# Gathering each expert's two vectors as two transfers of 4096-byte rows instead of one of 8192

## The chip, the cores and the metric

One Trainium2 chip, of which this kernel uses one core. The metric is the device time of one execution in microseconds (us); lower is better. The core's engines are TensorE (PE, matrix products), VectorE (DVE), ScalarE (ACT), GpSimd (POOL) and SyncE (SP, which issues plain transfers). Sixteen DMA engines move data between HBM and the on-chip memory (SBUF).

## What is computed

One inference step of a decoder layer for 512 prompt tokens (with 16 meta tokens ahead of them) and 8 sample tokens, model width 1024, all in fp32: a normalisation, two token mixers (an SSD and a GLA), their gates and output projection, and then a channel mixer called PEER. The change lies in the channel mixer alone:

```python
def block(xb):
    qh = (xb @ w_q).reshape(PEER_BLOCK, PEER_HEADS, 2, PEER_DQ // 2)
    scores = jnp.einsum('thcd,chkd->thck', qh, sub_keys)
    sv, si = lax.top_k(scores, PEER_TOPK)
    cand = sv[:, :, 0, :, None] + sv[:, :, 1, None, :]        # 16 x 16 candidates
    cidx = si[:, :, 0, :, None] * PEER_N_KEYS + si[:, :, 1, None, :]
    best, pos = lax.top_k(cand, PEER_TOPK)
    idx = jnp.take_along_axis(cidx, pos, axis=-1)             # 16 of 16384 experts
    gate = jax.nn.softmax(best, axis=-1)
    hid = jax.nn.gelu(jnp.einsum('thkd,td->thk', expert_u[idx], xb))
    return jnp.einsum('thk,thkd->td', gate * hid, expert_v[idx])
```

Each token has 8 heads, and each head picks 16 experts out of 16384. An expert is one input vector u (1024 floats, dotted with the token) and one output vector v (1024 floats, added with a weight). So 520 tokens gather 520 x 8 x 16 pairs of vectors, 8192 bytes a pair.

## The kernel before

The stages run one after the other: stage_norm, stage_ssd, stage_gla, stage_post, stage_out and, last, stage_peer, which takes the second half of the time and holds the change. The host lays u and v of an expert side by side in one array `experts` of 16384 rows of 2048 floats.

stage_peer works in 33 units (`UNITS`). A prompt unit is one tile of 128 tokens and one head; one unit in the middle holds the samples, with 64 rows (8 tokens x 8 heads). The order is tiles 0 and 1 alternating over the eight heads, the samples, then tiles 2 and 3 alternating. A unit has 16 slots, one for each chosen expert, so there are 528 slots. A slot goes through all engines in this order:

- POOL issues one indirect DMA (L1650) that gathers 128 rows of 8192 bytes, one expert for each token, into a row buffer. There are 8 buffers (`RING`), and 4 more (`MORE`, carved from hnT and query_w) once the queries of all heads are done (`peer_row`). POOL waits for `used`, PE's signal that the buffer's last user is through, before it issues.
- DVE waits for `row_here` and takes the dot product of the u half with the token's vector (L1778).
- ACT, for two slots at a time, applies gelu (L1819), multiplies with the gate (L1822) and writes a diagonal 128 x 128 matrix with the weights (L1829). There are 6 such matrices (`DIAGS`).
- PE waits for `diag_done` and multiplies the diagonal matrix with the v half (L1922), which adds weight times v into two PSUM banks. Its last product of a slot counts up `used`.

Between the dots, DVE carries out in small steps the choice of experts for the unit two ahead (`choose`): maxima, their places, and at the end the index list `idx` (L1732) and the gates (L1734). POOL waits for all of a unit's steps (`CHOICE_STEPS`) before its first gather. In the first half of the stage PE also computes the queries (L1882) and scores (L1892) of the heads to come, at fixed slots (`QUERY_AT`, `SCORES_AT`). `finish` adds a finished tile to the residual, normalises it and hands it to SP.

Of the kernel before, what the change touches and what calls it, by code (L numbers as in the profile page):

```python
# [29 lines left out]
U32 = mybir.dt.uint32  # L30

P = 128
# [1501 lines left out]

def stage_peer(nc, k):
    PAIR, DIAGS = 2, 6
    CHOICE_STEPS = 26

    QUERY_AT = {2: (0, 0), 6: (0, 1), 11: (1, 0), 15: (1, 1)}
    SCORES_AT = 24  # L1540
# [5 lines left out]
    with ExitStack() as ctx:  # L1546
# [5 lines left out]
        wf = sb("wf", [P, D])  # L1552
        hnb = sb("hnb", [P, 3, D])
        x1b = sb("x1b", [P, 2, D])
        idx = sb("idx", [P, NSLOTS], U32)
        gates = sb("gates", [P, NSLOTS])
        sc = sb("sc", [P, TILES * EH, 2 * NKEYS])
        ssc = sb("ssc", [SROWS, 2 * NKEYS])
# [23 lines left out]
        esum = sb("esum", [P, 1])  # L1582
        ins_here, dot_done, diag_done, used = map(sem, ("ins_here", "dot_done", "diag_done", "used"))
        x1_here, hn_here = ([sem(f"{what}_here{j}") for j in range(2)] for what in ("x1", "hn"))
        row_here = [sem(f"row_here{j}") for j in range(RING + MORE)]
        choice, exp_done, hn_rep, hn_rep_done = map(sem, ("choice", "exp_done", "hn_rep", "hn_rep_done"))
        fin_done, fsq_done, fmean, froot, finv, out_ready, out_done = map(
            sem, ("fin_done", "fsq_done", "fmean", "froot", "finv", "out_ready", "out_done"))
# [49 lines left out]
        @block.gpsimd  # L1638
        def _(pool):
            for n in range(len(UNITS)):  # L1640
                m = rows_in(n)
                pool.wait_ge(choice, (n + 1) * CHOICE_STEPS)
                for s in range(SLOTS):
                    slot = n * SLOTS + s
                    row, before = peer_row(slot)
                    if before >= 0:
                        pool.wait_ge(used, before + 1)
                    elif slot >= RING:
                        pool.wait_ge(computed, 3 * EH)
                    nc.gpsimd.indirect_dma_start(row_of(row)[0:m, :], None, k.dram["experts"],  # L1650
                                                 bass.IndirectOffsetOnAxis(idx[0:m, slot:slot + 1], 0)).then_inc(row_here[row], 16)

        @block.vector
        def _(dve):
            def choose(n):
# [73 lines left out]
                dve.wait_ge(exp_done, n + 1)  # L1729
                step(nc.vector.reciprocal(esum[0:m], esum[0:m]))  # L1730
                after(23)
                step(nc.vector.scalar_tensor_tensor(idx[0:m, cols], pick[0:m, 0, :], float(NKEYS), pick[0:m, 1, :], ALU.mult, ALU.add))  # L1732
                after(24)
                step(nc.vector.tensor_scalar(gates[0:m, cols], ex[0:m], esum[0:m], None, ALU.mult))  # L1734
                assert count[0] == CHOICE_STEPS, count[0]
# [27 lines left out]
            for n, (tile, h) in enumerate(UNITS):  # L1763
# [9 lines left out]
                for s in range(SLOTS):  # L1773
                    slot = n * SLOTS + s
                    row = peer_row(slot)[0]
                    dve.wait_ge(row_here[row], 16 * peer_use(slot))
                    u = row_of(row)[0:m, 0:D]
                    nc.vector.tensor_tensor_reduce(out=u, in0=u, in1=hn, scale=1.0, scalar=0.0, op0=ALU.mult, op1=ALU.add,  # L1778
                                                   accum_out=hid[0:m, n % 2, s:s + 1]).then_inc(dot_done, 1)
                    next(ahead, None)  # L1780
                    if s in FINISH_AT:
                        next(ending, None)
                    if n == SAMPLE_UNIT - 2 and s == SLOTS - 1:
                        dve.wait_ge(hn_rep, 1)
                        for half, b in enumerate(REP):
                            last = nc.vector.tensor_copy(hnb[0:SROWS, 2, half * 512:half * 512 + 512], ps[b][0:SROWS, :])
                        last.then_inc(hn_rep_done, 1)
# [84 lines left out]
        def _(pe):  # L1872
# [29 lines left out]
            for n, (tile, h) in enumerate(UNITS):  # L1902
# [10 lines left out]
                for s in range(SLOTS):  # L1913
# [4 lines left out]
                        scores(head)  # L1918
                    pe.wait_ge(diag_done, slot + 1)
                    row = peer_row(slot)[0]  # L1920
                    for half, b in enumerate(ACC[tile]):
                        last = nc.tensor.matmul(ps[b][0:width, :], diag[0:m, slot % DIAGS, 0:width],  # L1922
                                                row_of(row)[0:m, D + half * 512:D + half * 512 + 512],
                                                start=s == 0 and h == 0, stop=s == SLOTS - 1 and (tile == "samples" or h == EH - 1))
# [170 lines left out]
```

## Time and profile before

| | |
|---|---|
| time before, median of 3 runs | 2672.04 us (2667.86 to 2681.26) |
| the profiled execution | 2675.15 us |
| its span in the profile | 2673.3 us |
| first gather issued | 1293.5 us after the span's start |
| PE, DVE, ACT, POOL busy, share of the span | 82%, 57%, 36%, 25% |
| moved by DMA in all, by the gathers | 693.45 MB, 545.29 MB |

The shares are means over the whole span, and the stages differ. What the change is worth has to be read in the last stage, from 1293.5 us on. POOL's busy time is the time in which it makes up gathers, not the time in which the data move.

### The profile page before, as it was taken

The page shows a single profiled execution, that of the slowest core. Times are in us where ns is not written, and L with a number is a line of the kernel's source. Part 1 is how long each engine was busy: PE and PEld are TensorE (multiplying, and loading weights), DVE is VectorE, ACT ScalarE, POOL GpSimd, SP SyncE. Part 2 cuts the span into 40 slices and gives each one's busy share as a digit, 9 for nine tenths or more (in the row PEclk, how much of TensorE's full clock was granted, in tenths as well). Part 3 has the DMA queues.
Part 4 walks back from the last instruction along what each step waited for, and adds up shares of the span by engine and source line. Part 5 has one row for each costly group of instructions (what it writes and reads, how often), then busy time and mean ns, then how long its engine had stood idle before and what let it go on. Part 6 is the DMA issues. An engine that isn't in the chain of part 4 may idle for free.

```text
span 2673.3 us, 28251 instructions
## 1 busy us (share of the span) xinstructions
PE 2200.9 (82%) x10089; PEld 1423.2 (53%) x10104; DVE 1531.4 (57%) x3228; ACT 954.5 (36%) x2458; POOL 655.1 (25%) x636
## 2 busy tenths in 40 slices
PE   5889987889788997978899998997769777777776
PEld 4868654766488997978544544442212222222222
DVE  3567673233356546533566666666656666666664
ACT  2545432222244444422233333333334333333333
POOL 0101120111100000000244443444424344434431
PEclk7999997999699999989999999999977999999999
DMA  2312312122244653553699999999999999999996
GB/s 73 110 61 70 115 68 79 33 67 84 71 134 141 183 148 106 180 199 112 274 420 421 421 421 421 419 421 421 421 255 403 422 421 421 421 421 421 421 422 254
DMA packets 200223, 693.45 MB, mean 259 GB/s; under 512 B 17569, under 2 KB 113377, under 8 KB 131346
## 3 DMA queue, kind: packets, MB, share of 16 engines
q0 software_dynamic: 75008, 545.29, 50.1%
q1 hardware_dynamic: 125074, 146.34, 17.4%
q8 instruction: 80, 1.31, 0.2%
q14 instruction: 61, 0.50, 0.1%
HBM read 670.71 MB, written 20.81 MB: 259 GB/s over the span
## 4 chain that ended last, share of the span: by engine, by line
DMA 31%; PE 15%; DVE 3%; ACT 2%; issue 1%; POOL 1%; another core or an unknown queue 0%; ACTq 0%; POOLq 0%; DVEq 0%
DMA p_rows<-in_experts,p_idx 25%; PE bank L1922 12%; DMA query_w<-in_experts,p_idx 5%; PE bank L1882 3%; DVE p_rows L1778 2%; ACT p_diag L1829 1%; POOL p_rows L1650 1%; ACT p_weight L1822 1%; PE bank L1892 1%; ACT p_gel L1819 0%; DVE query_w L1778 0%; ACT L1841 0%; ACT L1819 0%; ACT p_sc L1808 0%
## 5 line engine op out<-in xcount | busy, mean ns | idle before, releaser
L1922 PE MATMUL bank<-p_rows,p_diag 128*128 128x512 f32 (+1 forms) x1680 | 791.2, 618 | 203.4 <-ACT p_diag L1829 203.3
L1650 POOL DMA_INDIRECT p_rows<-in_experts,p_idx x420 | 443.8, 1057 | 1239.1 <-DVE p_tv L1678 607.2
L1778 DVE CUSTOM_DVE_ANT_0 p_rows<-p_rows,p_hnb 128x1024 f32<-128x1024 f32 (+1 forms) x420 | 514.7, 1225 | 376.3 <-DMA p_rows<-in_experts,p_idx 373.5
L1922 PEld LDWEIGHTS bank<-p_rows,p_diag 128*128 128x128 f32 (+1 forms) x1680 | 310.2, 192 | 666.2 <-issue 344.8
L160 PE MATMUL bank<-x_hi,w_hi 128*128 128x264 f32 (+2 forms) x1152 | 346.8, 301 | 56.3 <-DVE w_lo L154 51.0
L1819 ACT ACTIVATE p_gel<-p_hid 128x2 f32<-128x2 f32 (+1 forms) x264 | 53.8, 204 | 848.1 <-DVE p_hid L1778 847.6
L154 DVE TENSOR_TENSOR w_lo<-raw_w,w_hi 128x1024 fp32r<-128x1024 f32 x176 | 218.8, 1243 | 234.7 <-ACT w_hi L146 234.4
L161 PE MATMUL bank<-x_lo,w_hi 128*128 128x264 f32 (+2 forms) x1152 | 335.7, 291 | 0.0
L162 PE MATMUL bank<-x_hi,w_lo 128*128 128x264 f32 (+2 forms) x1152 | 334.8, 291 | 0.0
L160 PEld LDWEIGHTS bank<-x_hi,w_hi 128*128 128x128 f32 x1152 | 225.5, 196 | 64.6 <-DVE w_lo L154 49.0
L146 ACT CAST w_hi<-raw_w 128x1024 fp32r<-128x1024 f32 x176 | 184.1, 1046 | 136.8 <-PE bank L162 136.8
L161 PEld LDWEIGHTS bank<-x_lo,w_hi 128*128 128x128 f32 x1152 | 225.4, 196 | 0.9
L162 PEld LDWEIGHTS bank<-x_hi,w_lo 128*128 128x128 f32 x1152 | 225.2, 195 | 0.0
L1829 ACT ACTIVATE p_diag<-ident,p_weight 128x128 f32<-128x128 f32 x512 | 177.5, 394 | 8.3
L1922 PE MATMUL bank<-query_w,p_diag 128*128 128x512 f32 (+1 forms) x216 | 106.4, 638 | 33.7 <-ACT p_diag L1829 33.7
L1822 ACT ACTIVATE p_weight<-p_gel,p_gates 128x1 f32<-128x1 f32 (+1 forms) x528 | 126.6, 286 | 8.8
L1922 PE MATMUL bank<-hnT,p_diag 128*128 128x512 f32 (+1 forms) x216 | 102.9, 621 | 30.6 <-ACT p_diag L1829 30.6
L160 PE MATMUL bank<-w_hi,x_hi 128*128 128x256 f32 x352 | 102.9, 292 | 22.2 <-DVE x_lo L1456 19.2
L1882 PE MATMUL bank<-hnT,query_w 128*128 128x260 f32 x512 | 118.3, 387 | 2.0 <-ACT p_ssc_head L1812 1.5
L1882 PEld LDWEIGHTS bank<-hnT,query_w 128*128 128x128 f32 x512 | 98.3, 192 | 27.7 <-issue 13.8
L161 PE MATMUL bank<-w_lo,x_hi 128*128 128x256 f32 x352 | 100.8, 286 | 0.0
L162 PE MATMUL bank<-w_hi,x_lo 128*128 128x256 f32 x352 | 100.5, 286 | 0.0
(357 smaller groups left out, 3094.2 us busy)
## 6 DMA issues: line engine op xcount, KB each, us to landing
raw_w<-in_w_merge SPq DMA_DIRECT2D x80, 512.0 KB, 3.7
raw_w<-in_w_z SPq DMA_DIRECT2D x32, 512.0 KB, 4.2
raw_w<-in_w_ssd SPq DMA_DIRECT2D x24, 512.0 KB, 4.8
s_sst<-in_state_ssd SPq DMA_DIRECT2D x4, 2048.0 KB, 8.8
o_sssd<-s_sst SPq DMA_DIRECT2D x16, 512.0 KB, 2.6
raw_w<-in_w_gla SPq DMA_DIRECT2D x16, 512.0 KB, 4.4
raw_w<-in_w_g SPq DMA_DIRECT2D x16, 512.0 KB, 4.2
query_w<-in_w_query SPq DMA_DIRECT2D x8, 1024.0 KB, 9.2
```

The lines of the kernel that those rows point to most:

```text
L146: nc.scalar.copy(k.wh[:, n % 2, :], k.raw[:, n % PIECE_BUFS, :]).then_inc(k.round_done, 1)
L154: nc.vector.tensor_tensor(k.wl[:, n % 2, :], k.raw[:, n % PIECE_BUFS, :], k.wh[:, n % 2, :], ALU.subtract).then_inc(k.split_done, 1)
L160: nc.tensor.matmul(out, a_hi, b_hi, start=start, stop=False)
L161: nc.tensor.matmul(out, a_hi, b_lo, start=False, stop=False)
L162: return nc.tensor.matmul(out, a_lo, b_hi, start=False, stop=stop)
L1650: nc.gpsimd.indirect_dma_start(row_of(row)[0:m, :], None, k.dram["experts"], bass.IndirectOffsetOnAxis(idx[0:m, slot:slot + 1], 0)).then_i ...
L1778: nc.vector.tensor_tensor_reduce(out=u, in0=u, in1=hn, scale=1.0, scalar=0.0, op0=ALU.mult, op1=ALU.add, accum_out=hid[0:m, n % 2, s:s + 1 ...
L1819: k.alink(act, nc.scalar.activation(gel[0:m, par, two], hid[0:m, par, two], ACT.Gelu))
L1822: last = nc.scalar.activation(weight[0:m, par, s:s + 1], gel[0:m, par, s:s + 1], ACT.Copy, scale=gates[0:m, slot:slot + 1])
L1829: nc.scalar.activation(diag[0:m, slot % DIAGS, 0:width], to, ACT.Copy, scale=weight[0:m, par, s:s + 1]).then_inc(diag_done, 1)
L1882: last = nc.tensor.matmul(ps[Q[s][half]][:, 0:TOK // 2], w[:, kt, s * P:(s + 1) * P], k.hnT[:, kt, cols], start=kt == 0, stop=kt == KD - 1)
L1922: last = nc.tensor.matmul(ps[b][0:width, :], diag[0:m, slot % DIAGS, 0:width], row_of(row)[0:m, D + half * 512:D + half * 512 + 512], star ...
```

## The change

The experts' array is read as 32768 rows of 1024 floats; u of expert e is row 2e and v is row 2e + 1. Each slot's gather becomes two indirect DMAs, one for u and one for v, with an index list and a semaphore each. DVE waits for u alone; PE now waits for v before its products. The choice has two steps more: the index goes to a new tile `best`, and from it come the two lists. The bytes, the row buffers, their reuse and everything else stay.

```diff
@@ -1534,7 +1534,7 @@
 
 def stage_peer(nc, k):
     PAIR, DIAGS = 2, 6
-    CHOICE_STEPS = 26
+    CHOICE_STEPS = 28
 
     QUERY_AT = {2: (0, 0), 6: (0, 1), 11: (1, 0), 15: (1, 1)}
     SCORES_AT = 24
@@ -1552,7 +1552,8 @@
         wf = sb("wf", [P, D])
         hnb = sb("hnb", [P, 3, D])
         x1b = sb("x1b", [P, 2, D])
-        idx = sb("idx", [P, NSLOTS], U32)
+        idx = sb("idx", [P, 2, NSLOTS], U32)
+        best = sb("best", [P, TOPK])
         gates = sb("gates", [P, NSLOTS])
         sc = sb("sc", [P, TILES * EH, 2 * NKEYS])
         ssc = sb("ssc", [SROWS, 2 * NKEYS])
@@ -1582,7 +1583,7 @@
         esum = sb("esum", [P, 1])
         ins_here, dot_done, diag_done, used = map(sem, ("ins_here", "dot_done", "diag_done", "used"))
         x1_here, hn_here = ([sem(f"{what}_here{j}") for j in range(2)] for what in ("x1", "hn"))
-        row_here = [sem(f"row_here{j}") for j in range(RING + MORE)]
+        u_here, v_here = ([sem(f"{half}_here{j}") for j in range(RING + MORE)] for half in "uv")
         choice, exp_done, hn_rep, hn_rep_done = map(sem, ("choice", "exp_done", "hn_rep", "hn_rep_done"))
         fin_done, fsq_done, fmean, froot, finv, out_ready, out_done = map(
             sem, ("fin_done", "fsq_done", "fmean", "froot", "finv", "out_ready", "out_done"))
@@ -1647,8 +1648,10 @@
                         pool.wait_ge(used, before + 1)
                     elif slot >= RING:
                         pool.wait_ge(computed, 3 * EH)
-                    nc.gpsimd.indirect_dma_start(row_of(row)[0:m, :], None, k.dram["experts"],
-                                                 bass.IndirectOffsetOnAxis(idx[0:m, slot:slot + 1], 0)).then_inc(row_here[row], 16)
+                    for half, here in enumerate((u_here, v_here)):
+                        at = slice(half * D, half * D + D)
+                        nc.gpsimd.indirect_dma_start(row_of(row)[0:m, at], None, k.dram["experts"].rearrange("e (half d) -> (e half) d", half=2),
+                                                     bass.IndirectOffsetOnAxis(idx[0:m, half, slot:slot + 1], 0)).then_inc(here[row], 16)
 
         @block.vector
         def _(dve):
@@ -1729,7 +1732,10 @@
                 dve.wait_ge(exp_done, n + 1)
                 step(nc.vector.reciprocal(esum[0:m], esum[0:m]))
                 after(23)
-                step(nc.vector.scalar_tensor_tensor(idx[0:m, cols], pick[0:m, 0, :], float(NKEYS), pick[0:m, 1, :], ALU.mult, ALU.add))
+                step(nc.vector.scalar_tensor_tensor(best[0:m], pick[0:m, 0, :], float(NKEYS), pick[0:m, 1, :], ALU.mult, ALU.add))
+                after(25)
+                step(nc.vector.tensor_scalar(idx[0:m, 0, cols], best[0:m], 2.0, None, ALU.mult))
+                step(nc.vector.tensor_scalar(idx[0:m, 1, cols], best[0:m], 2.0, 1.0, ALU.mult, ALU.add))
                 after(24)
                 step(nc.vector.tensor_scalar(gates[0:m, cols], ex[0:m], esum[0:m], None, ALU.mult))
                 assert count[0] == CHOICE_STEPS, count[0]
@@ -1773,7 +1779,7 @@
                 for s in range(SLOTS):
                     slot = n * SLOTS + s
                     row = peer_row(slot)[0]
-                    dve.wait_ge(row_here[row], 16 * peer_use(slot))
+                    dve.wait_ge(u_here[row], 16 * peer_use(slot))
                     u = row_of(row)[0:m, 0:D]
                     nc.vector.tensor_tensor_reduce(out=u, in0=u, in1=hn, scale=1.0, scalar=0.0, op0=ALU.mult, op1=ALU.add,
                                                    accum_out=hid[0:m, n % 2, s:s + 1]).then_inc(dot_done, 1)
@@ -1918,6 +1924,7 @@
                         scores(head)
                     pe.wait_ge(diag_done, slot + 1)
                     row = peer_row(slot)[0]
+                    pe.wait_ge(v_here[row], 16 * peer_use(slot))
                     for half, b in enumerate(ACC[tile]):
                         last = nc.tensor.matmul(ps[b][0:width, :], diag[0:m, slot % DIAGS, 0:width],
                                                 row_of(row)[0:m, D + half * 512:D + half * 512 + 512],
```

## Rows read from the trace of the kernel before

**Rows 1.** The page, parts 2 and 4: 40 slices of 66.8 us, and the chain's shares.

```profile
PEclk7999997999699999989999999999977999999999
DMA  2312312122244653553699999999999999999996
GB/s 73 110 61 70 115 68 79 33 67 84 71 134 141 183 148 106 180 199 112 274 420 421 421 421 421 419 421 421 421 255 403 422 421 421 421 421 421 421 422 254
...
DMA p_rows<-in_experts,p_idx 25%; PE bank L1922 12%; DMA query_w<-in_experts,p_idx 5%; PE bank L1882 3%; DVE p_rows L1778 2%; ACT p_diag L1829 1%; POOL p_rows L1650 1%; ACT p_weight L1822 1%; PE bank L1892 1%; ACT p_gel L1819 0%; DVE query_w L1778 0%; ACT L1841 0%; ACT L1819 0%; ACT p_sc L1808 0%
```

**Rows 2.** The page, part 3: DMA queues.

```profile
DMA packets 200223, 693.45 MB, mean 259 GB/s; under 512 B 17569, under 2 KB 113377, under 8 KB 131346
...
q0 software_dynamic: 75008, 545.29, 50.1%
```

**Rows 3.** The page, part 5: gathers, dots, weighted sums.

```profile
L1922 PE MATMUL bank<-p_rows,p_diag 128*128 128x512 f32 (+1 forms) x1680 | 791.2, 618 | 203.4 <-ACT p_diag L1829 203.3
L1650 POOL DMA_INDIRECT p_rows<-in_experts,p_idx x420 | 443.8, 1057 | 1239.1 <-DVE p_tv L1678 607.2
L1778 DVE CUSTOM_DVE_ANT_0 p_rows<-p_rows,p_hnb 128x1024 f32<-128x1024 f32 (+1 forms) x420 | 514.7, 1225 | 376.3 <-DMA p_rows<-in_experts,p_idx 373.5
```

**Rows 4.** Windows of the last stage; from:to, then length, busy time (count) by engine.

```profile
core 0: us, PE busy (x) PEld busy (x) DVE busy (x) ACT busy (x) POOL busy (x), PEclk, DMA share, GB/s
1320.00:1900.00 580.00, 513.15 (x1412) 255.59 (x1411) 380.57 (x961) 210.83 (x663) 249.98 (x233) 0.99 1.01 419
...
2070.00:2650.00 580.00, 428.88 (x922) 166.63 (x920) 376.12 (x917) 198.59 (x632) 227.51 (x225) 0.99 1.00 417
...
1700.00:1800.00 100.00, 91.50 (x267) 46.43 (x265) 67.11 (x167) 39.90 (x122) 43.71 (x41) 1.00 1.01 420
2100.00:2200.00 100.00, 73.70 (x160) 28.56 (x159) 67.15 (x172) 33.48 (x108) 40.27 (x40) 1.00 1.01 421
...
1964.00:1984.00 20.00, 12.59 (x24) 3.32 (x24) 11.59 (x34) 3.93 (x16) 5.44 (x6) 0.75 1.01 230
2004.00:2024.00 20.00, 20.00 (x24) 3.06 (x23) 14.51 (x38) 10.03 (x25) 7.28 (x6) 0.50 1.01 409
```

**Rows 5.** Windows of earlier stages, plain transfers alone.

```profile
544.30:545.30 1.00, 1.00 (x5) 0.19 (x3) 0.68 (x2) 0.00 (x0) 0.00 (x0) 1.00 1.00 406
602.80:603.80 1.00, 1.00 (x5) 0.19 (x3) 0.71 (x2) 0.00 (x0) 0.00 (x0) 1.00 0.98 397
661.30:662.30 1.00, 1.00 (x5) 0.19 (x3) 0.74 (x2) 0.00 (x0) 0.00 (x0) 1.00 1.03 418
950.00:1020.00 70.00, 66.54 (x498) 62.36 (x497) 34.92 (x54) 33.78 (x72) 0.00 (x0) 0.99 0.45 129
850.00:945.00 95.00, 95.00 (x796) 94.33 (x795) 48.69 (x54) 38.19 (x46) 0.00 (x0) 1.00 0.61 183
```

**Rows 6.** Timeline of POOL: start, duration, what, and the idle time before it.

```profile
1294.97 0.94 POOL L1650 DMA_INDIRECT p_rows<-in_experts,p_idx  x1 [0.30 <-issue]
1296.21 0.93 POOL L1650 DMA_INDIRECT p_rows<-in_experts,p_idx  x1 [0.30 <-issue]
...
1585.47 1.48 POOL L1650 DMA_INDIRECT p_rows<-in_experts,p_idx  x1 [0.30 <-issue]
...
1595.06 1.83 POOL L1650 DMA_INDIRECT p_rows<-in_experts,p_idx  x1 [0.54 <-PE bank L1922]
...
2205.04 0.94 POOL L1650 DMA_INDIRECT p_rows<-in_experts,p_idx  x1 [2.32 <-PE bank L1922]
```

**Rows 7.** Timeline of DVE, the same moments.

```profile
1584.92 1.22 DVE L1778 CUSTOM_DVE_ANT_0 p_rows<-p_rows,p_hnb 128x1024 f32<-128x1024 f32 x1 [0.57 <-DMA p_rows<-in_experts,p_idx]
...
1594.86 1.23 DVE L1778 CUSTOM_DVE_ANT_0 p_rows<-p_rows,p_hnb 128x1024 f32<-128x1024 f32 x1 [0.74 <-DMA p_rows<-in_experts,p_idx]
...
2205.28 1.23 DVE L1778 CUSTOM_DVE_ANT_0 p_rows<-p_rows,p_hnb 128x1024 f32<-128x1024 f32 x1 [0.84 <-DMA p_rows<-in_experts,p_idx]
2207.77 1.23 DVE L1778 CUSTOM_DVE_ANT_0 p_rows<-p_rows,p_hnb 128x1024 f32<-128x1024 f32 x1 [1.09 <-DMA p_rows<-in_experts,p_idx]
```

**Rows 8.** Waits, 2100 to 2600 us: total, times, longest.

```profile
POOL p_rows L1650 <- PE bank L1922: 188.6, 121, 3.2
...
DVE p_rows L1778 <- DMA p_rows<-in_experts,p_idx: 112.4, 133, 1.8
```

**Rows 9.** Groups of DVE, 2100 to 2600 us.

```profile
L1714 DVE TENSOR_SCALAR p_ab<-p_bp 128x16 uint32<-128x16 uint32 x12 | 2.0, 170 | 0.0
...
L1732 DVE SCALAR_TENSOR_TENSOR p_idx<-p_pick 128x16 uint32<-128x16 f32 x12 | 1.9, 155 | 0.0
```

**Rows 10.** Timeline, the last slot and the end.

```profile
2658.62 1.22 DVE L1778 CUSTOM_DVE_ANT_0 p_rows<-p_rows,p_hnb 128x1024 f32<-128x1024 f32 x1
...
2661.09 3.70 PE L1922 MATMUL bank<-p_rows,p_diag 128*128 128x512 f32 x8 [1.95 <-ACT p_diag L1829]
```

## Prediction

> **What bounds the kernel now.** I read the slices of the page first. From the twentieth on, which is the channel mixer, the DMA engines are full and move 421 GB/s in nearly every slice, while PE's clock is near its full level [rows 1]. The chain of waits agrees: its largest parts are two kinds of gather, 25% and 5% of the span [rows 1]. Then the windows: 419 GB/s at a DMA share of 1.01 from 1320 to 1900 us, 417 at 1.00 from 2070 to 2650, where PE is busy for 88% and 74% and DVE for two thirds [rows 4]. The waits of a stretch in the second half say the same from the other side: DVE waits for a landing before its dots (112 us in 133 waits), and POOL waits for PE to give a row buffer back (189 us in 121) [rows 8]. Nobody waits for POOL. The reader is to see a stage paced by transport, with everything else in its shadow.
>
> The pace: a slot moves 128 x 8192 = 1,048,576 bytes, which at 421 GB/s take 2.491 us; the dots of two consecutive slots start at 2205.28 and 2207.77, 2.49 apart [rows 7].
>
> **What the change does to transport.** The gathers' queue carried 75008 packets [rows 2]: 66560 rows of 8192 bytes (512 slots of 128, 16 of 64) and 8448 more, which is 16 for each of 528 gathers, the completion signals. After the change it is 133120 rows and 16896 signals for the same bytes. What a packet costs beyond its bytes comes from windows in which one size moves alone. I divide each rate by its share and by 16 engines.
> - Gathered 8192-byte rows, 421 GB/s at 1.01: 26.05 bytes per ns, so 314.5 ns a row [rows 4].
> - 4096-byte rows (state stores of the GLA stage, the engines full): 406 at 1.00, 397 at 0.98, 418 at 1.03, all 405 to 406 GB/s at a full share, so 161.6 ns a row [rows 5].
> - 512-byte rows (weights), 129 at 0.45: 28.6 ns [rows 5].
>
> The line through the first and the last has 9.5 ns a packet plus 0.0372 ns a byte, and gives 162.0 ns for 4096 bytes where 161.6 was read: the cost per packet holds over all three. Each engine gets per slot 8 rows and 1 signal more, 9 x 9.5 = 86 ns of record time, or 85 ns of time at a share of 1.01. The pace goes from 2.491 to 2.576 us (+3.4%).
>
> How many slots go at that pace: the two long windows move 243 + 242 MB, 462 slots [rows 4], and the 16 sample slots also run with full DMA engines (share 1.01 at 230 GB/s [rows 4]). 478 x 0.085 = **+40.6 us**. The other 50 slots, at the stage's start and where PE runs at its lower level behind the samples (0.50 of full, busy for all 20 of 20 us [rows 4]), are bound by other things; I count half of them, **+2.1**.
>
> Bounds of this price. Below: the best rate per share read for 4096-byte rows is 406, which is what I use, but those are stores from SBUF; if gathered halves move like gathered wholes the price is nothing (a case below). Above: the nearest loads of 4096-byte rows reach 183 GB/s at 0.61, or 218 ns a row [rows 5], which would be 3.46 us a slot and +460 us. These loads come one at a time into empty queues, so their start-up is in it; the gathers have several rows queued behind them, so I take the full-share windows.
>
> The Trainium skill, "DMA: Bandwidth & Descriptors", section "Why small descriptors are slow", gives 3 cycles a packet beside 32 bytes a cycle. By it two half rows would take 262 cycles where one takes 259, +1.2%, and the sum would have +15 in place of +43. The three window rates above ask for three times that, so the windows decide.
>
> **POOL.** One issue takes 0.94 us when nothing holds it and the next follows 0.30 later [rows 6], so a slot's two issues need 2.48 us of a 2.576 us slot. Until now it was 1.24 of 2.49. This is the narrow place. The mean issue takes 1.057 [rows 3] because some are held. The issue at 1585.47 took 1.48 and ended 0.81 after the dot that began at 1584.92 and took 1.22; the one at 1595.06 took 1.83 and ended 0.80 after the dot of 1594.86 to 1596.09; the issue at 2205.04, ahead of the dot at 2205.28, took 0.94 [rows 6, 7]. So an issue is held until the dot's end if a moment about 0.94 - 0.81 = 0.13 us after its start falls into a dot; later it is not. A held issue ends 0.81 after the dot; the next one's moment is 0.81 + 0.30 + 0.13 = 1.24 after it. Between dots there are 2.576 - 1.225 = 1.35 us, so the second passes, and the third, at 2.48, is held by the next dot for 0.10 us. Two halves per dot is exactly the pace of transport, with 0.11 us to spare. For regular dots I take nothing. In the 50 disturbed slots the excess of the mean issue applies, 50 x 0.117 = 6, of which I take **+5**.
>
> The Trainium skill, "SBUF — State Buffer", section "SBUF: two separate sides", says that a VectorE operation with two SBUF inputs and a GpSimd one that reads SBUF exclude each other for a whole instruction. The held issues agree; the dot at 2205.28 took its usual 1.23 inside a running issue, so the whole issue doesn't hold it. By the rule or by the rows, the sum stays.
>
> **The rest.** The choice gets two small operations more, like those of 0.16 and 0.17 us [rows 9], 33 times, some 11 us of DVE in a stage where DVE waits 112 us in 500 for landings [rows 8]; without that cover it would be 11 us. Only ahead of the first gather is it bare: **+0.3**. PE gets one wait more per slot. From its dot's start a slot needs 2.47 us to its products [rows 10], and v lands half a slot, 1.29 us, after u, so v is there first. Queued behind the wait are the slot's four products and the queries, for which ACT, DVE's choice and POOL's reuse of the rows wait. Handling the wait itself costs between nothing and 0.30 us (POOL's gap between instructions [rows 6]); PE idles 0.29 us a slot in the first half and 0.65 in the second [rows 4], so I take nothing; bare, the upper end would be 158 us. DVE's wait ends half a slot sooner, which shows only at the end, where the last dot (2658.62) also stands behind a normalisation: **-1.0** [rows 10]. POOL's wait for the buffer stands once per slot as before. SP's queue is untouched.
>
> **Sum.** 40.6 + 2.1 + 5 + 0.3 - 1.0 = +47.0 on the profiled execution's 2675.15: 2722.2. The median of the runs lies 3.1 below that execution, so **2719 us**. 0.5% (13 us) is about what a measurement of this kernel can tell from no change.
>
> **Rivals.**
> - *Transport stays the bound* (the forecast): 0.56, its own range 2700 to 2745.
> - *POOL becomes the bound*: 0.33. With the mean issue a slot takes 2 x (1.057 + 0.30) = 2.71 us: 0.223 x 528 = +118, less 1 at the end, 2789. If dots fall anywhere in POOL's rhythm, each catches one issue (1.225 wide in a pitch of 1.24) and holds it for half a dot: 2.48 + 0.61 = 3.09, +317, 2986. It decides where the gap between dots falls under 1.24 us or the queue of gathered rows has drained. For it: the 0.11 us of room, and that POOL can no longer make up for a delay (it could issue at twice the pace of transport). Against: the dots go by landings, so a slower transport widens the gap.
> - *Half rows move like whole rows*: 0.08; 2672. For it the 4096-byte windows are only a microsecond each; against it they agree within 1 GB/s. The Trainium skill, "DMA: Bandwidth & Descriptors", "Specifications", puts full rate at 512 bytes and above, which would be this case; the 512-byte window above, 18 bytes per ns against 26, speaks against it.
> - *Faster*: 0.03. Place: rounds of the row buffers that are bound by latency and not by transport, at the stage's start and behind the samples. There u's earlier landing takes 1.25 us off a round; eleven such rounds, with half rows free, give -14 and 2658. It decides only if the price per packet is nothing and there are that many rounds; the windows at 1.00 and 1.01 leave room for few.
>
> **Range and chances.** Low 2690 leaves out the last two cases (0.11). High 2840 takes in the first figure of the POOL case with 50 us more and leaves out some 0.08 of it: 0.19 in all. Faster 0.04, within 0.5% 0.09, slower 0.87.
>
> **What the profile after would show.** Right: the gathers' queue with 150016 packets; windows of the last stage at about 407 GB/s and a share of 1.00; dots 2.58 apart; DVE still waiting for landings; POOL busy near 75 of 100 us, with issues of 0.94 (half rows cost POOL the same, for there are as many). The POOL case would show as a DMA share under 0.95 there, POOL's idle time down to 0.30 after each issue, and landings short after their issues. Wrong it would also be if an issue of half rows took less than 0.9 us, if PE showed idle time that ends with v's landing, or if PE's clock fell in the longer gaps.

## The result, and the profile after

The changed kernel takes 2715.49 us (median of 4 runs), beside 2676.65 for the kernel before in the same comparison (4 runs). One of the four runs took 7421 us, which nothing here explains and which did not come back in the six runs of experiment 5; the other three took 2708.62, 2712.35 and 2718.64, and the ratio is that of their median: 1.0134, 95% interval 1.0091 to 1.0176. A second series (experiment 5) gave 2709.55 beside 2675.72, ratio 1.0118 (1.0093 to 1.0143). So it is slower by 34 to 36 us.

The profiled execution took 2718.64 us (span 2716.7). From the first gather's issue to the end of the span it is 2716.7 - 1299.6 = 1417.1 us, where before it was 2673.3 - 1293.5 = 1379.8. So the last stage is 37.3 us longer. The other 6.1 us of the two spans' difference lie ahead of the first gather, where the two kernels have the same instructions but for two operations of 0.17 us. They are chance: in experiments 6 and 3, with the same instructions up to there, the first gather starts at 1294.3 and 1285.4 us.

The page of the changed kernel, parts 2 to 6 (compare [rows 1 to 3]; part 6 has the median time from issue to landing):

```profile
PEclk7999997999699998989999999999968999999999
DMA  2321312022245643553899999999999999999997
GB/s 78 102 82 47 113 67 86 26 75 87 69 126 152 181 140 117 179 179 125 331 410 410 410 409 409 409 407 406 407 260 378 409 402 410 409 404 406 406 405 286
...
q0 software_dynamic: 150016, 545.33, 51.5%
...
POOL 25%; PE 11%; issue 9%; DMA 7%; DVE 1%; ACT 1%; POOLq 0%; ACTq 0%
...
L1653 POOL DMA_INDIRECT p_rows<-in_experts,p_idx x840 | 838.9, 999 | 867.3 <-DVE p_tv L1681 605.2
L1929 PE MATMUL bank<-p_rows,p_diag 128*128 128x512 f32 (+1 forms) x1680 | 794.5, 620 | 226.6 <-ACT p_diag L1835 220.9
L1784 DVE CUSTOM_DVE_ANT_0 p_rows<-p_rows,p_hnb 128x1024 f32<-128x1024 f32 (+1 forms) x420 | 514.7, 1226 | 396.5 <-DMA p_rows<-in_experts,p_idx 396.5
...
p_rows<-in_experts,p_idx POOLq DMA_INDIRECT x840, 11.9
```

The reader is to see three things. The packets have doubled for the same bytes (here each row of 4096 bytes is one packet). The slices that had 421 GB/s now have 402 to 410, with the DMA engines as full as before. And the chain has another face: its largest part was the gathers' transfers (25% and 5%, [rows 1]), now it is POOL with 25% and "issue" with 9%, and DMA has 7%. Taken alone this line says that POOL has become the bound.

Windows of the changed kernel, the same stretches as in [rows 4] and one more:

```profile
core 0: us, PE busy (x) PEld busy (x) DVE busy (x) ACT busy (x) POOL busy (x), PEclk, DMA share, GB/s
1320.00:1900.00 580.00, 499.41 (x1390) 250.75 (x1389) 376.14 (x964) 206.63 (x648) 440.83 (x443) 0.99 1.03 409
2070.00:2650.00 580.00, 419.96 (x899) 163.29 (x897) 378.69 (x959) 198.53 (x620) 443.99 (x447) 0.99 1.02 404
...
2100.00:2200.00 100.00, 71.81 (x156) 27.72 (x154) 65.96 (x167) 35.26 (x108) 76.31 (x78) 1.00 1.02 409
...
2100.00:2600.00 500.00, 358.17 (x772) 139.19 (x770) 329.35 (x844) 168.72 (x532) 382.12 (x386) 1.00 1.02 407
```

Waits of the changed kernel, 2100 to 2600 us (compare [rows 8]):

```profile
DVE p_rows L1784 <- DMA p_rows<-in_experts,p_idx: 112.0, 128, 1.9
POOL p_rows L1653 <- issue: 78.4, 257, 0.3
...
POOL p_rows L1653 <- PE bank L1929: 0.3, 1, 0.3
```

Timelines of the changed kernel, POOL's and then DVE's:

```profile
2202.10 1.02 POOL L1653 DMA_INDIRECT p_rows<-in_experts,p_idx  x1 [0.30 <-issue]
2203.42 0.94 POOL L1653 DMA_INDIRECT hnT<-in_experts,p_idx  x1 [0.31 <-issue]
2204.66 1.01 POOL L1653 DMA_INDIRECT hnT<-in_experts,p_idx  x1 [0.30 <-issue]
2205.98 0.94 POOL L1653 DMA_INDIRECT hnT<-in_experts,p_idx  x1 [0.30 <-issue]
```

```profile
2201.08 1.23 DVE L1784 CUSTOM_DVE_ANT_0 p_rows<-p_rows,p_hnb 128x1024 f32<-128x1024 f32 x1 [0.65 <-DMA p_rows<-in_experts,p_idx]
2203.64 1.23 DVE L1784 CUSTOM_DVE_ANT_0 p_rows<-p_rows,p_hnb 128x1024 f32<-128x1024 f32 x1 [0.73 <-DMA p_rows<-in_experts,p_idx]
2206.30 1.23 DVE L1784 CUSTOM_DVE_ANT_0 p_rows<-p_rows,p_hnb 128x1024 f32<-128x1024 f32 x1 [0.63 <-DMA p_rows<-in_experts,p_idx]
```

A slot at 407 GB/s takes 1,048,576 / 407,000 = 2.576 us. DVE waits for landings as long as before. POOL hardly waits for PE any more (0.3 us where it was 189), and each issue follows 0.30 us behind the last: busy 382.12 of 500 us, and 386 x 0.30 = 116 of gaps, together 498. So two things are full at once, the DMA engines (share 1.02) and POOL (nothing left but its own gaps). The prediction had one as the sign of its forecast and the other as the sign of its main rival. The experiments had to say which of the two sets the pace.

### The profile page after: what moved, and what is told of

Its sections match the earlier page's. It is cut to its first block, busy times and chain, and to the rows that moved or that the text cites. A ratio compares the mean times of both kernels' runs of the same rounds, so it can differ in the third digit from the quotient of the medians.

```text
span 2716.7 us, 29370 instructions
## 1 busy us (share of the span) xinstructions
PE 2212.8 (81%) x10089; PEld 1429.4 (53%) x10104; DVE 1543.1 (57%) x3294; ACT 954.8 (35%) x2458; POOL 1158.9 (43%) x1164
## 3 DMA queue, kind: packets, MB, share of 16 engines
q0 software_dynamic: 150016, 545.33, 51.5%
## 4 chain that ended last, share of the span: by engine, by line
POOL 25%; PE 11%; issue 9%; DMA 7%; DVE 1%; ACT 1%; POOLq 0%; ACTq 0%
POOL p_rows L1653 18%; PE bank L1929 7%; DMA p_rows<-in_experts,p_idx 7%; POOL hnT L1653 3%; POOL query_w L1653 3%; PE bank L1888 3%; DVE p_rows L1784 1%; ACT p_diag L1835 0%; PE bank L1898 0%; ACT p_weight L1828 0%; ACT p_gel L1825 0%; ACT L1847 0%; PE bank L1913 0%; DVE p_x1b L1762 0%; ACT p_q L1807 0%
## 5 line engine op out<-in xcount | busy, mean ns | idle before, releaser
L1653 POOL DMA_INDIRECT p_rows<-in_experts,p_idx x840 | 838.9, 999 | 867.3 <-DVE p_tv L1681 605.2
L1653 POOL DMA_INDIRECT hnT<-in_experts,p_idx x108 | 110.7, 1025 | 34.2 <-issue 31.7
L1653 POOL DMA_INDIRECT query_w<-in_experts,p_idx x108 | 108.8, 1007 | 34.8 <-issue 32.0
L1105 POOL TENSOR_TENSOR g_qa<-g_qT,g_ep 128x512 f32<-128x512 f32 x4 | 7.1, 1773 | 256.2 <-ACT g_cdg L1010 256.2
## 6 DMA issues: line engine op xcount, KB each, us to landing
p_rows<-in_experts,p_idx POOLq DMA_INDIRECT x840, 11.9
```

Of the source, the lines that this page charges most:

```text
L1653: nc.gpsimd.indirect_dma_start(row_of(row)[0:m, at], None, k.dram["experts"].rearrange("e (half d) -> (e half) d", half=2), bass.IndirectO ...
```

## The experiments

"Transport" (T) is the theory that the DMA engines set the pace, at a price for each byte and each row moved; the rivals put it down to POOL's issues or to the waits. The diffs are cut: "..." stands for lines left out. Each kernel is compared with the kernel before on the same chip (before: 2675.7 to 2677.4 us in each comparison).

**1 and 2. The second issue alone, with few pieces and with many.** To the kernel before, whose row goes whole as one gather, each slot adds a second gather of 64-byte pieces into a tile of their own: for 16 partitions (16 pieces and 16 signals more a slot), or for all m rows (128 and 16, as many as the change adds). DVE waits for both.

```diff
+        extra = sb("extra", [P, RING + MORE, 16])
...
+                    few = 16
+                    nc.gpsimd.indirect_dma_start(extra[0:few, row, :], None, k.dram["experts"].rearrange("e (c d) -> (e c) d", d=16),
+                                                 bass.IndirectOffsetOnAxis(idx[0:few, slot:slot + 1], 0)).then_inc(row_here[row], 16)
...
-                    dve.wait_ge(row_here[row], 16 * peer_use(slot))
+                    dve.wait_ge(row_here[row], 32 * peer_use(slot))
```

Experiment 2 has `few = m`.

> The kernel before, whole rows of 8192 bytes, with a second gather in every slot that fetches 64 bytes into a spare tile for 16 partitions only; DVE waits for both. It doubles POOL's issues and adds to each DMA engine about one packet of 64 bytes and one signal a slot. Theory T (the cost of the change is the cost per packet in transport): 12 + 9.5 = 21 ns a slot, 478 x 0.021 = +10, about 2686 us where the kernel before takes 2676. Theory P (the cost is POOL's: two issues of 1.24 us a slot, with what the dots hold of them, fill the 2.576 us that the changed kernel takes): the slot stays near 2.57 us and the time near 2714, less only if an issue for 16 rows is much shorter than 0.94 us.

> As the run with 16 rows, but the second gather fetches 64 bytes for all rows of the slot (128, or 64 in the sample unit). Packets and signals are then as many as in the changed kernel, and the large rows are still whole. Theory T: 8 packets of 12 ns and a signal of 9.5 are 105 ns a slot, 478 x 0.104 = +50, about 2726, which is 40 above the run with 16 rows. Theory P: the same 2714 as with 16 rows, since POOL issues as often.

Measured: with 16 rows 2676.93 us, ratio 0.9997 (0.9978 to 1.0017). With 128 rows 2705.39, ratio 1.0100 (1.0065 to 1.0134). The same window, of the first and then of the second:

```profile
2100.00:2600.00 500.00, 370.64 (x792) 144.27 (x792) 329.02 (x821) 170.97 (x540) 379.91 (x395) 0.99 1.01 415
```

```profile
2100.00:2600.00 500.00, 361.82 (x774) 140.95 (x774) 325.13 (x824) 170.94 (x537) 382.50 (x386) 0.99 1.01 408
```

In both, POOL issues twice a slot and is busy for 76% of the time, like the changed kernel's. In the first the time shows no cost (the interval allows 6 us less to 5 more; T had +10, P the changed kernel's 2714), though the chain of waits of this kernel too has POOL as its largest part (19%, with DMA at 13%). In the second, whole rows with the changed kernel's number of pieces go at 1,056,768 / 408,000 = 2.590 us a slot, beside 2.576. The step from 16 to 128 pieces costs 28.5 us of the changed kernel's 34 to 36; T had 40 for it and P nothing.

What is counted here are pieces, not the packets of the profile. The gathers' queue of the first, the second and, for later, experiment 9:

```profile
q0 software_dynamic: 91904, 545.87, 50.6%
```

```profile
q0 software_dynamic: 91904, 549.59, 51.2%
```

```profile
q0 software_dynamic: 116736, 528.29, 51.0%
```

Experiments 1 and 2 have equally many packets: where the first has one of 64 bytes for each engine and slot, the second has one of 512, which can only be 8 pieces. (In experiment 9 the v rows of 3840 bytes stand in pairs, as packets of 7680; the rows of 4096 bytes stand alone.) So from 16 to 128 each engine gets 7 pieces more in the same number of packets, and 448 bytes, which by the prediction's 0.0372 ns a byte are 17 ns a slot or 9 us. The other 20 us are the price of the pieces, some 5 ns each.

One rival is left by this pair: an issue for 16 rows that nothing holds takes POOL 0.85 us, one for 128 rows 0.94, so experiment 1 relieves POOL as well. Experiment 3 relieves POOL without changing what is moved.

**3. The changed kernel with dots over half of u.** The dot takes the first 512 columns alone, so it is shorter and holds POOL's issues less. Half of the dot product is left out.

```diff
+                    u = row_of(row)[0:m, 0:D // 2]
+                    nc.vector.tensor_tensor_reduce(out=u, in0=u, in1=hn[:, 0:D // 2], scale=1.0, scalar=0.0, op0=ALU.mult, op1=ALU.add,
```

> The changed kernel with each dot taken over the first 512 columns only (half of the dot product is left out), so that a dot takes about 0.69 us in place of 1.225 and holds fewer of POOL's issues. Transport is the same. Theory T: no change against the changed kernel, 2715 (within 5), the slot 2.576. Theory P: POOL's two issues need 2.48 us and the holds are the rest; with short dots the slot falls towards 2.49 and the time to about 2677.

Measured: 2708.13 us, ratio 1.0128 (1.0083 to 1.0173), 409 GB/s at 1.03, POOL's mean issue 970 ns where the changed kernel has 999. That is no difference from the changed kernel's 2709.55 (1.0093 to 1.0143): what dots cost POOL does not reach the time.

The traces show it slot by slot. From the starts of the dots and the ends of POOL's issues (slots counted from 0; the last column is the median of 20 slots from there on):

| kernel | dots of slots 30 to 230, mean distance | of slots 310 to 510 | from a slot's last issue to its dot, at slot 310 and at 500 |
|---|---|---|---|
| before | 2.550 us | 2.512 us | 22.2 and 22.4 us |
| experiment 1 | 2.574 | 2.531 | 11.9 and 10.6 |
| experiment 2 | 2.623 | 2.584 | 10.8 and 9.5 |
| changed | 2.626 | 2.588 | 10.8 and 10.8 |
| changed, experiment 5 | 2.627 | 2.588 | 9.5 and 9.5 |
| experiment 3 | 2.627 | 2.593 | 13.6 and 20.3 |

In the changed kernel POOL keeps one distance from the dots over 200 slots: their holds keep it in step. With short dots it gets through a slot's two issues in 2.55 us (0.974 + 0.964 and the gaps) and runs ahead, from 13.6 us to 20.3, yet the dots stay 2.59 apart. So the pace is not POOL's but that of the landings. The table also shows that the second gather of experiment 1 isn't quite free in the steady stretches: 0.02 us a slot, which is what T had for its pieces and signals (0.021); around the samples that trace wins 4 us back, for a reason that isn't known. Each row of the table is one execution.

**4. The changed kernel with lighter v rows.** v's gather takes 2048 bytes a row in place of 4096, with as many rows and issues (116736 packets by the profile, since these rows stand in pairs too). PE takes the same 512 columns for both products, so half of v is left out.

```diff
+                        at, parts = (slice(0, D), 2) if half == 0 else (slice(D, D + 512), 4)
...
+                step(nc.vector.tensor_scalar(idx[0:m, 1, cols], best[0:m], 4.0, 2.0, ALU.mult, ALU.add))
...
-                                                row_of(row)[0:m, D + half * 512:D + half * 512 + 512],
+                                                row_of(row)[0:m, D:D + 512],
```

> The changed kernel with a v gather of 2048 bytes a row in place of 4096; PE uses the same 512 columns for both of its products, so half of v is left out. Transport needs only 8 x 161.6 + 8 x 85.7 + 19 ns, 1.98 us a slot, and no longer sets the pace: the run shows what POOL's issues alone allow. Theory T with a POOL that is held by dots as the rows of before show: the slot is 2.48 us plus what the dots hold, somewhere between 2.5 and 3.0, so 2680 to 2945, and POOL's idle time is 0.30 after every issue. Theory P in its simplest form (POOL already sets the pace of the changed kernel at 2.57): the time stays at 2715. A POOL without holds would give 2.48 and 2671.

Measured: 2865.60 us, ratio 1.0695 (1.0659 to 1.0732). A quarter fewer bytes, and 156 us more than the changed kernel in experiment 5. Window, POOL's group in it, and landings:

```profile
2100.00:2600.00 500.00, 364.41 (x689) 137.47 (x688) 289.37 (x749) 150.25 (x470) 396.67 (x340) 0.90 0.84 269
```

```profile
L1653 POOL DMA_INDIRECT p_rows<-in_experts,p_idx x228 | 270.4, 1186 | 69.5 <-issue 63.7 <-PE bank L1929 5.8
```

```profile
p_rows<-in_experts,p_idx POOLq DMA_INDIRECT x840, 4.9
```

These are all the signs that the prediction named for its POOL case: a DMA share of 0.84, gaps of 0.30, landings 4.9 us behind their issues (the changed kernel: 11.9). A dot starts 2.6 us after its slot's last issue, at slot 310 as at 500. The timelines, POOL's and DVE's, show where the issues get long:

```profile
2222.89 0.95 POOL L1653 DMA_INDIRECT p_rows<-in_experts,p_idx  x1 [0.30 <-issue]
2224.14 1.64 POOL L1653 DMA_INDIRECT p_rows<-in_experts,p_idx  x1 [0.31 <-issue]
2226.09 0.95 POOL L1653 DMA_INDIRECT p_rows<-in_experts,p_idx  x1 [0.30 <-issue]
2227.34 1.41 POOL L1653 DMA_INDIRECT p_rows<-in_experts,p_idx  x1 [0.31 <-issue]
```

```profile
2223.74 1.23 DVE L1784 CUSTOM_DVE_ANT_0 p_rows<-p_rows,p_hnb 128x1024 f32<-128x1024 f32 x1 [1.65 <-DMA p_rows<-in_experts,p_idx]
...
2226.71 1.23 DVE L1784 CUSTOM_DVE_ANT_0 p_rows<-p_rows,p_hnb 128x1024 f32<-128x1024 f32 x1 [1.34 <-DMA p_rows<-in_experts,p_idx]
```

The issue of 2224.14 ends at 2225.78, 0.81 us after the dot that ends at 2224.97; the one of 2227.34 at 2228.75, 0.81 after the dot that ends at 2227.94. It is the hold that the prediction read from [rows 6, 7]. Not every issue is held; with the 0.30 of gap the window's mean of 1186 ns makes 2 x 1.486 = 2.97 us a slot, beside 2.92 by the rate (786,432 bytes at 269 GB/s).

**5 to 7. The changed kernel again, one joint wait, the index steps alone.** Experiment 5 is the changed kernel. In 6, DVE waits for both halves ahead of its dot and PE for neither. In 7 each row goes whole as one gather again, and only the choice's two extra steps stay.

```diff
@@ experiment 6, to the changed kernel
                     dve.wait_ge(u_here[row], 16 * peer_use(slot))
+                    dve.wait_ge(v_here[row], 16 * peer_use(slot))
...
-                    pe.wait_ge(v_here[row], 16 * peer_use(slot))
@@ experiment 7, to the changed kernel
+                    nc.gpsimd.indirect_dma_start(row_of(row)[0:m, :], None, k.dram["experts"],
+                                                 bass.IndirectOffsetOnAxis(idx[0:m, 0, slot:slot + 1], 0)).then_inc(u_here[row], 16)
...
+                step(nc.vector.tensor_scalar(idx[0:m, 0, cols], best[0:m], 1.0, None, ALU.mult))
...
-                    pe.wait_ge(v_here[row], 16 * peer_use(slot))
```

> The changed kernel once more, beside the kernel before on this chip, for a narrower ratio. Both theories: 1.013 to 1.015 times the kernel before, about 2713 where that takes 2676.

> The changed kernel with the waiting apart undone: DVE waits for u and v before each dot, PE has no wait for v. Transport and POOL stay. Theory T: only the last slot's 1 us is lost, so +1 against the changed kernel, which can't be told from 0. If PE's extra wait costs (up to 0.30 us a slot where PE is nearly full), the time falls by up to 40. If the dots, now in the rhythm of v's landings, met POOL's issues at other moments, POOL's issues would be held differently and the slot would leave 2.576.

> The kernel before (one gather of 8192 bytes a slot, DVE waits once, PE not at all) with the two additional index steps of the choice. Both theories: +0.3 at the first unit and nothing later, 2676, ratio 1.000. If the additional DVE steps cost in the stage, up to +11.

Measured: experiment 5 2709.55 us, 1.0118 (1.0093 to 1.0143); 6 2707.92, 1.0105 (1.0083 to 1.0128); 7 2677.26, 0.9995 (0.9981 to 1.0009). The ratio of 5 is a little under the forecast's 1.013 to 1.015. Waiting for the halves apart neither helps nor costs, and the index steps (some 0.17 us each) cost nothing.

**8. Light v rows with short dots.** Experiment 4 with the dot of experiment 3. If the hold makes 4 slow, the short dot must take most of the loss back; if smaller rows are slow by themselves, it can't.

> The run with a v gather of 2048 bytes a row (half of v left out) and in addition dots over 512 columns only (half of the dot product left out). The light v gather alone gave a slot of 2.93 us, slower than the changed kernel in spite of a quarter fewer bytes. Theory H (POOL's issues are held by dots): with dots of 0.69 in place of 1.225 us fewer issues are held and for less time, so the slot falls to between 2.5 and 2.75, the time to between 2680 and 2810, and POOL's mean issue from 1.18 towards 1.0 us. Rival R (rows of 2048 bytes, or mixed sizes, are slow in transport): the slot stays at 2.93 and the time at 2866.

Measured: 2683.55 us, 1.0019 (1.0002 to 1.0036).

```profile
2100.00:2600.00 500.00, 372.89 (x768) 144.70 (x768) 222.05 (x828) 167.31 (x528) 383.02 (x384) 0.96 0.90 302
```

This is in the forecast's 2680 to 2810. A dot of 0.69 us in place of 1.23, on an engine that in experiment 4 waits 1.27 us on average for a landing ahead of each dot, takes 182 us off. In experiment 3 the same edit took off nothing. So the dot's length matters where the queue of gathers has run dry and not where transport is the bound. At a share of 0.90 this kernel is still POOL's: 2.60 us a slot.

**9 to 11. How far the changed kernel is from that edge.** v comes from an array of its own with W columns (960, 896, 768); PE's second product overlaps the first, so the last columns of v are left out and some count twice.

```diff
@@ experiment 9, to the changed kernel
+                        at = slice(half * D, half * D + D) if half == 0 else slice(D, D + 960)
+                        src = k.dram["experts"].rearrange("e (half d) -> (e half) d", half=2) if half == 0 else k.dram["v_part"]
...
+                                                row_of(row)[0:m, D + half * 448:D + half * 448 + 512],
```

> The changed kernel with a v gather of 960 of the 1024 columns (rows of 3840 bytes from an array of their own; PE's two products overlap by 64 columns, so the output side is not the reference's). Transport by the cost per packet: 2.51 us a slot, 1.28 between two dots. Theory L (lock: POOL gets two issues between two dots only where that gap is over 1.24 us, and falls far back where it is not): the gap suffices, so the slot is 2.51 to 2.55 and the time 2680 to 2700, under the changed kernel's 2710. Rival G (gradual: the holds grow evenly as v gets lighter, from 2.584 us a slot at 1024 columns to 2.93 at 512): 2.63 us a slot and about 2733.

> The same with 896 columns (3584 bytes; the products overlap by 128 columns). Transport: 2.43 us a slot, 1.21 between two dots. Theory L: the gap is too short, one of two issues is held by each dot, the queue of gathered rows drains and the slot leaves 2.5 for 2.65 to 2.95: 2750 to 2870. Rival G: 2.67 us a slot, 2755. If POOL were not held at all: 2.48 and 2671.

> The same with 768 columns (3072 bytes; the products overlap by 256 columns). Transport: 2.28 us a slot. Theory L: as with 512 columns, a slot near 2.93 us and 2866, and no trend with the bytes any more. Rival G: halfway, 2.76 us a slot and 2800.

Measured, with experiments 5 and 4 at the two ends:

| columns of v | us | ratio (interval) | GB/s, DMA share, 2100 to 2600 | us a slot |
|---|---|---|---|---|
| 1024 (exp. 5) | 2709.55 | 1.0118 (1.0093 to 1.0143) | 406, 1.02 | 2.58 |
| 960 | 2761.18 | 1.0308 (1.0263 to 1.0354) | 376, 0.99 | 2.70 |
| 896 | 2848.09 | 1.0622 (1.0575 to 1.0670) | 343, 0.95 | 2.87 |
| 768 | 2909.27 | 1.0842 (1.0793 to 1.0891) | 296, 0.87 | 3.10 |
| 512 (exp. 4) | 2865.60 | 1.0695 (1.0659 to 1.0732) | 269, 0.84 | 2.92 |

Six per cent less of v, 3% of a slot's bytes, makes the kernel 52 us slower. My forecast for 960 columns (2680 to 2700) was a miss: it had transport at 2.51 us a slot and so 1.28 between dots, still over the 1.24 that two issues want, by 0.04. My guess is that the landings scatter by more than that (two dots of the changed kernel above follow at 2.56 and 2.66 us); no run shows it. 896 columns came out within the forecast's 2750 to 2870. The window of 960 columns and POOL's issues of v in it:

```profile
2100.00:2600.00 500.00, 367.30 (x744) 142.84 (x743) 314.98 (x811) 160.66 (x509) 387.04 (x371) 0.95 0.99 376
```

```profile
L1654 POOL DMA_INDIRECT p_rows<-in_v_part,p_idx x122 | 136.0, 1115 | 37.2 <-issue 37.2
```

Note the share: 0.99 looks full, while the rate has fallen from 407 to 376, and a dot starts 4.1 us (slot 310) and 3.5 us (slot 500) after its slot's last issue, so the queue has run dry. PE's clock is lower in these kernels (0.95 of full at 960 columns, 0.88 at 768), but POOL's waits that end with PE are no longer than its gap, 0.3 us. For 768 columns the time was above both expectations (2866 and 2800); why 768 is slower than 512 these runs don't tell. At 768 it is the issues of u that are held (1388 ns against 1074 for v), at 960 those of v (1115 against 957), so which of the two falls into the dot differs.

**12. 960 columns with short dots.** The same test as experiment 8, beside the edge.

> The run with 960 columns of v (2761 us, 2.71 us a slot where transport needs 2.51) with dots over 512 columns only (half of the dot product left out too). Theory H (what was lost are POOL's issues held by dots, 0.04 us of room being too little for uneven dots): dots of 0.69 us leave 1.82 us between them, so the slot returns to 2.51 to 2.55 and the time to 2680 to 2705, under the changed kernel with short dots (2708). Rival R (rows of 3840 bytes, or a second source array, are slow in transport): no change, 2761.

Measured: 2667.02 us, 0.9953 (0.9935 to 0.9970), 399 GB/s at 1.01, landings 10.0 us behind their issues. That is under the forecast's 2680 to 2705, which missed. The short dot takes 94 us off, so neither the second array nor rows of 3840 bytes made experiment 9 slow. Beside experiment 3, which has the same short dot and full rows, it is 41 us faster, 0.078 us for each of 528 slots. Each of 16 engines has 8 x 256 = 2048 bytes less a slot, which by the prediction's 0.0372 ns a byte is 0.076 us. With the hold out of the way, fewer bytes are faster, by what bytes cost; that the profile counts 33280 packets less brought nothing more that could be seen. But the room is small here too: the time from a slot's last issue to its dot falls from 9.6 us at slot 310 to 3.6 at 500, so towards the end the queue runs dry again.

No kernel here that computes all that the reference asks for is faster than the kernel before.

## Why the prediction was right

**Which bound.** Transport stays the bound: shown by experiments 1 and 2 (a second issue costs next to nothing, what it carries does) and 3 (POOL, less held, gets 7 us further ahead of the dots, and the pace stays). The chain of waits, with POOL at 25% and DMA at 7%, pointed the other way, and so did POOL's gaps of 0.30. Both say only that POOL has no slack left, and even that comes from the holds, which keep it in step with the dots. What told the cases apart was how much lies in the queue of gathers: 11.9 us from issue to landing in the changed kernel, over four slots, against 4.9 (experiment 4) and 6.2 (experiment 9) where POOL sets the pace.

**Rows and pace.** 150016 packets and 2.576 us a slot by the rate in the second half came out as forecast; dots follow at 2.56 and 2.66 us where 2.58 was named, and the issue of half rows takes 0.94 us as said. The term was +40.6, the whole stage came out 37.3 longer and the times 34 to 36. By the dots the stage divides so: 200 slots of the first half +15.4, 200 of the second +15.2, the first 30 slots +0.3, the 80 around the samples +4.6, the end +1.9. So a steady slot got 0.076 to 0.077 us longer, where the prediction had 0.085. It took 421 GB/s, 2.491 us, for the pace of the dots, but in the kernel before they are 2.512 apart in the second half (the rows landed get further ahead of the dots, from 3.6 slots at 2100 us to 5.2 at 2600; in the changed kernel from 3.2 to 3.8). Also, the 16 sample slots have 64 rows, so they get half of the additional rows; counting them whole is 0.6 us too much. By a steady slot an additional row or signal costs 8.5 ns, by the whole stage 37.3 us / (528 x 9) = 7.8, and by the times 7.1 to 7.5, where the three windows [rows 4, 5] gave 9.5. The gathered 4096-byte rows themselves were not in the trace of before; the stores of GLA that stood in for them were near enough.

The rule that was weighed, 3 cycles a packet (the Trainium skill, "DMA: Bandwidth & Descriptors", "Why small descriptors are slow"), would by an estimate have given +1.2% of pace; the windows have 421 to 407 GB/s, 3.4%. By that estimate the sum was +15; measured is +34 to +36.

**POOL.** Forecast: the second issue of a slot passes free and the third is held by 0.10 us, with 0.11 us to spare. The timeline has 0.94 and 1.01 to 1.02 in turn; over slots 310 to 510 the two issues take 0.937 and 1.040 us on average, a hold of 0.10. Nothing was taken for regular dots, and experiment 3 shows that nothing was right. The +5 for disturbed slots and the +2.1 for slots that other things bind didn't show: the 80 slots around the samples grew by 4.6 us, no more than 80 steady ones would. The forecast's +47.0 is 9.7 over the measured stage: 6.4 are the small terms together (2.1 + 5 + 0.3 - 1.0), and 3.3 the main one. That 2719 us lies so near 2715.49 is in part luck: that median has the run of 7421 us among its four, and without it the kernel takes 2712.35, or 2709.55 in the second series. In the profiled execution (forecast 2722.2, measured 2718.64) the 6.1 us ahead of the first gather make up for part of what the sum had too much.

**Small terms.** Index steps nothing (experiment 7); PE's wait nothing (experiment 6, within the intervals). The end was forecast 1.0 us shorter by the earlier wait of DVE, and that failed: the last dot starts right behind the final normalisation, as it did in [rows 10]. The timeline of the changed kernel's end:

```profile
2699.13 1.28 DVE L1762 SCALAR_TENSOR_TENSOR p_x1b<-p_x1b,p_fss,p_wf 128x1024 f32<-128x1024 f32 x1
2700.33 1.22 DVE L1784 CUSTOM_DVE_ANT_0 p_rows<-p_rows,p_hnb 128x1024 f32<-128x1024 f32 x1
...
2702.79 5.40 PE L1929 MATMUL bank<-p_rows,p_diag 128*128 128x512 f32 x8 [1.95 <-ACT p_diag L1835]
```

From the last dot to the end of the span it is 16.4 us where it was 14.7, because the eight last products take 5.40 us where they took 3.70. That is PE's clock and not the change: from 2703.0 to 2708.2 us 0.67 of full was granted on average (3.4 us at the lower level), in the kernel before 1.00 over the same products, and in experiment 5, the same kernel again, they take 3.70:

```profile
2704.18 3.70 PE L1929 MATMUL bank<-p_rows,p_diag 128*128 128x512 f32 x8 [1.95 <-ACT p_diag L1835]
```

So 1.7 of the stage's 37.3 us belong to this one execution.

**The POOL rival.** It had 0.33, with 2789 and 2986 us (by its own terms the second is 2988). Its mechanism exists and its point of decision (gaps between dots near 1.24 us, a drained queue) was named rightly; the changed kernel stands about 0.1 us on the good side by that reckoning. With v rows 256 bytes shorter it wins (experiment 9).

## What to carry to other kernels

When a gather is split, count the rows first: here twice the rows for the same bytes cost some 3% of pace and 1.2 to 1.3% of the kernel, while twice the issues cost next to nothing as long as the queue stayed filled. Before a transport-bound loop is given fewer bytes or more issues, work out how much room the issuing engine has left: past its edge the kernel gets slower with fewer bytes, and the cure is a shorter VectorE operation. A chain that names the issuing engine doesn't settle it; look at whether its lead over the consumer holds, grows or falls, and double the issues without the rows.

## What the hardware showed that was not expected

- The cost of small pieces doesn't show in the profile's count of packets: experiments 1 and 2 have 91904 each and differ by 28.5 us, with one piece of 64 bytes in a packet and with eight.
- POOL is busy or in its gap all the time from slot 310 to 510 of the changed kernel and yet doesn't set the pace: its held issues keep it 10.8 us ahead of the dots over these slots. With the hold shortened (experiment 3) the lead grows to 20.3 us and the time stays.
- A DMA share of 0.99 (960 columns) with the rate down from 407 to 376 GB/s and the kernel 52 us slower: a share near 1 doesn't say that transport is the bound.
- The length of an operation on an engine that itself idles for landings (1.27 us on average ahead of a dot in experiment 4) is worth 182 us: 2865.60 us with a dot of 1.23 us, 2683.55 with one of 0.69, through the hold on GpSimd's issues. The Trainium skill, "SBUF — State Buffer", "SBUF: two separate sides", has the exclusion between such a pair; the held issues of experiment 4 agree (ends 0.81 us after a dot), while the issues of the changed kernel that pass in 0.94 us with a dot starting inside them (2203.42 and 2205.98 us, dots at 2203.64 and 2206.30 of the usual 1.23) don't agree with a hold of the whole instruction.
- The time is not monotonic in v's size: 2710, 2761, 2848, 2909 and 2866 us for 1024, 960, 896, 768 and 512 columns. The last step stays open.
